# Three weight units to a transfer in four places of the ring, in place of two in six places

**Profile.** One profiled execution on the slowest core, in us unless ns is written; L12 is line 12 of the kernel. 1 busy time (PEld: TensorE's weight loads), 2 busy tenths in 40 slices (PEclk: granted clock), 3 DMA queues, 4 the chain that ended last, 5 costly groups with the idle time before them and its releaser, 6 DMA issues.

```text
span 1221.2 us, 11951 instructions; the slowest of 8 cores (1216.0 to 1221.2 us)
## 1 busy us (share of the span) xinstructions
PE 1053.7 (86%) x5050; PEld 402.6 (33%) x5050; DVE 479.7 (39%) x764; ACT 102.0 (8%) x237; POOL 37.8 (3%) x68
## 2 busy tenths in 40 slices
PE   0377899898988999999999889989999999777766
PEld 0354564747521223333332211221212223232222
DVE  5767654645520222363221110140385686611002
ACT  0000010000000110101020100020101001014001
POOL 0000000000000000000000100020101011000001
PEclk9998899899998999999999999878889999999999
DMA  9999999999999999999999999999999999999995
GB/s 292 338 339 341 343 346 338 344 340 346 348 342 345 344 342 345 343 341 344 344 344 346 339 347 341 344 320 304 343 320 342 346 341 344 344 339 347 346 342 194
DMA packets 30135, 410.27 MB, mean 336 GB/s; under 512 B 3354, under 2 KB 3866, under 8 KB 5122
## 3 DMA queue, kind: packets, MB, share of 16 engines
q1 hardware_dynamic: 30082, 409.50, 98.1%
HBM read 408.21 MB, written 1.28 MB: 335 GB/s over the span
## 4 chain that ended last, share of the span: by engine, by line
DMA 52%; PE 44%; DVE 3%; issue 1%; ACT 0%; SPq 0%; DVEq 0%; ACTq 0%
DMA raw<-weights 52%; PE bank L450 31%; PE bank L547 5%; PE bank L506 2%; PE bank L550 2%; PE bank L638 1%; PE bank L470 1%; DVE acc L891 1%; DVE acc_odd L891 1%; PE bank L519 1%; PE bank L577 0%; PE bank L599 0%; PE bank L600 0%; DVE z L1043 0%; PE bank L587 0%
## 5 line engine op out<-in xcount | busy, mean ns | idle before, releaser
L450 PE MATMUL bank<-raw,h 128*64 128x512 f32 (+2 forms) x2560 | 486.7, 629 | 14.3 <-DMA raw<-weights 11.8
L450 PEld LDWEIGHTS bank<-raw,h 128*64 128x64 f32 (+2 forms) x2560 | 104.0, 122 | 340.1 <-issue 311.7
L891 DVE SCALAR_TENSOR_TENSOR acc<-raw,cond,acc 128x512 f32<-128x512 f32 x168 | 125.7, 748 | 213.3 <-DMA raw<-weights 213.2
L547 PE MATMUL bank<-h,raw 128*128 128x256 f32 x512 | 126.3, 409 | 28.1 <-DMA raw<-weights 28.1
L550 PE MATMUL bank<-raw,h 128*128 128x512 f32 x256 | 118.2, 615 | 16.4 <-DMA raw<-weights 16.4
L891 DVE SCALAR_TENSOR_TENSOR acc_odd<-raw,cond,acc_odd 128x512 f32<-128x512 f32 x168 | 125.4, 746 | 0.0
L547 PEld LDWEIGHTS bank<-h,raw 128*128 128x128 f32 x512 | 103.9, 206 | 50.1 <-DMA raw<-weights 34.3
L450 PE MATMUL bank<-raw,o 128*18 128x512 f32 (+1 forms) x512 | 101.2, 649 | 11.3 <-DMA raw<-weights 10.7
L1070 DVE TENSOR_TENSOR products<-u,cw 128x1612 f32<-128x1612 f32 x32 | 59.7, 1866 | 81.7 <-POOL u L1179 81.7
L506 PE MATMUL bank<-raw,uc 128*64 128x512 f32 x256 | 63.8, 641 | 24.7 <-DMA raw<-weights 24.6
L506 PE MATMUL bank<-raw,h 128*64 128x512 f32 x256 | 60.8, 614 | 17.7 <-DMA raw<-weights 17.7
(11 more groups left out here) (113 smaller groups left out, 418.1 us busy)
## 6 DMA issues: line engine op xcount, KB each, us to landing
raw<-weights SPq DMA_DIRECT2D x190, 2048.0 KB, 29.6
raw<-weights SPq DMA_DIRECT2D x3, 1024.0 KB, 10.9
cached<-cached SPq DMA_DIRECT2D x4, 640.0 KB, 29.7
x<-xT SPq DMA_DIRECT2D x2, 1024.0 KB, 30.6
raw<-weights SPq DMA_DIRECT2D x2, 512.0 KB, 31.3
cw<-conf_w SPq DMA_DIRECT2D x1, 496.0 KB, 32.7
new_k<-k_own SPq DMA_DIRECT2D x1, 416.0 KB, 32.3
new_v<-v_own SPq DMA_DIRECT2D x2, 208.0 KB
```

The lines of the kernel that those rows point to most:

```text
L450: mm = pe.matmul(bank[a][side * i:side * i + hi - lo, 0:CHUNK], tokens[:, lo:hi], w[:, c, :], start=k == 0, stop=k == last)
L547: mm = pe.matmul(out[:, b * TL:(b + 1) * TL], w[:, t, at:at + P], h[:, kk, :], start=kk == 0 and b == 0, stop=kk == KD - 1 and b == 1)
L891: dve.scalar_tensor_tensor(to[:], w[:, t, :], cond[:, kk:kk + 1], to[:], ALU.mult, ALU.add)\
```

**Starting point.**

- Time, median of 3 runs: 1225.85 us
- Profiled execution: its own time: 1223.02 us
- Its span, slowest of 8 cores (others from 1216.0): 1221.2 us
- PE (TensorE matmul) busy: 1053.7 us, 86%
- DVE (VectorE) busy: 479.7 us, 39%
- ACT (ScalarE) busy: 102.0 us, 8%
- DMA moved: 410.27 MB in 30135 packets, mean 336 GB/s
- Chain that ended last: DMA 52%, PE 44%, DVE 3%, issue 1%

**Reference program.**

```python
def reference(...):
    for l in range(DEPTH):                       # DEPTH = 2
        sh_c, sc_c, gt_c = adaln(c_ctx, w_ada[l], b_ada[l])   # silu(cond) @ w_ada + b_ada
        sh_s, sc_s, gt_s = adaln(c, w_ada[l], b_ada[l])
        h_p = y_p * (1.0 + sc_c) + sh_c
        h_s = y_s * (1.0 + sc_s) + sh_s
        if l % 2 == 0:    # h @ w_in_even (2048 x 16384): q k v ga bg cg xin gb; attention and a
            ...           # short convolution, each gated; then @ w_out_even (4096 x 2048)
        else:             # h @ w_in_odd (2048 x 12288): a b g; a * sigmoid(b), 31-tap convolution,
            ...           # layer norm, swish, gate; then @ w_out_odd (4096 x 2048)
        y_p = layernorm(ALPHA * y_p + gt_c * o_p, ln_g[l], ln_b[l])
        y_s = layernorm(ALPHA * y_s + gt_s * o_s, ln_g[l], ln_b[l])
```

**Change tried.** A transfer brings three units, so a row of it is 24 KB in place of 16 KB, and the ring has four places of three units in place of six of two: twelve units in both. `N_PAIRS` falls from 192 to 128. A place is refilled when all three of its units have been used. Unit 0 keeps its own transfer and units 1 and 2 come together after it; units 381 and 382 come together, and then unit 383 in two halves.

```diff
-PAIR = 2
+PAIR = 3
 PITCH = PAIR * SLOT + P
-RAW = 6
+RAW = 4
...
                 whole = unit_landed[m % RAW]
+                end = PAIR * SLOT
                 if m == 0:
-                    pieces = ((0, SLOT, first_unit), (SLOT, 2 * SLOT, whole))
+                    pieces = ((0, SLOT, first_unit), (SLOT, end, whole))
                 elif m == N_PAIRS - 1:
-                    pieces = ((0, SLOT, whole), (SLOT, SLOT + SLOT // 2, last_unit), (SLOT + SLOT // 2, 2 * SLOT, last_half))
+                    pieces = ((0, end - SLOT, whole), (end - SLOT, end - SLOT // 2, last_unit), (end - SLOT // 2, end, last_half))
                 else:
-                    pieces = ((0, 2 * SLOT, whole),)
+                    pieces = ((0, end, whole),)
```

**After the run.** New time over old: 1.0031, so close to no change.

The changed kernel took 1228.95 us (median of 16 runs; the kernel before 1225.65 us, also 16). The ratio is 1.0031, with a 95% interval of 1.0019 to 1.0044: by the ratio 3.8 us slower. Medians are of all executions, while a ratio leaves out the few in which the cores of one die ran slower at a lower clock, so the two can differ a little. The profiled execution has a span of 1223.3 us on its slowest core, 1221.2 us before. Experiments ran on three other chips, on which the kernel before took 1221 to 1228 us; each ratio is to the kernel before on the same chip.

The account below looks back on a forecast made before the run. The prediction took the transfers of weights to bound the kernel. It summed 1225.85 + 1.5 (smaller ring) + 0.9 (later stop) + 0.3 (end) to about 1228.5 us, with a range of 1222 to 1236 us.

Parts of the forecast that it names:

- the coarser landing at the end of the weights: At the end of the weights, units 381 and 382 landing together were counted as costing 0.3 us.
- two units land together 3.0 us before the last one, but TensorE already was the later one: At the end, the reason given for only 0.3 us: TensorE, not the landing, was already what came later.
- The ring term: Around the first layer norm, refilling a place only after its last unit loses transfers: 1.5 us plus 0.9 us.
- half a unit of ring less: In the ring, one unit on average used but not refilled, in place of half a unit: 1.5 us more lost.
- a later stop: TensorE reaches its stop at the first layer norm later: another 0 to 3 us, counted as 0.9 us.
- never won back: Transfers lost behind the layer norm stay lost, because the end of the kernel waits for transfers again.
- the prediction's price: At the first layer norm, a ring effectively half a unit smaller should lose 1.5 us.
- The stretch that the prediction read: From about 795 us, the layer norm stops TensorE; then 3.5 us a unit at clock 0.81, slower than units land.
- the 7 us lost behind the layer norm: In the kernel before, transfers at 324, 302 and 328 GB/s instead of 343 lost 1.7 + 3.6 + 1.7 us.
- the rate would stay the same: In busy stretches, 24 KB rows would leave the 343 GB/s unchanged, since the DMA engines are never idle.
- the path by which a third fewer packets would make the kernel faster: Rival: 20 ns saved on every third row boundary shrinks 1200 us of transfers by some 10, to about 1216; faster 0.14.

**Why the prediction was right in size and wrong on the main cause.**

The kernel became 0.31% slower (3.8 us by the ratio), where 1228.5 us, 2.7 us more, had been forecast. That the total came out close is luck: a term that was put too low and one that may have been put too high offset each other.

**The main cause is the coarser landing at the end of the weights**, and the prediction gave it 0.3 us. With only that end put into the kernel before, the time rose by 0.29% (0.13 to 0.45%), as much as the whole change cost. With five of the last six units made to wait for one landing there, it rose by 0.83% (0.70 to 0.96%), 10.2 us where the work behind that landing gives 8.3 at full clock. In the changed kernel, with its refill at the layer norm mended, taking the old end back gave 1222.54 in place of 1225.09 us, and 0.08% of loss was left (-0.11 to 0.27%). It need not be the only cause, as is said below. The step that failed is "two units land together 3.0 us before the last one, but TensorE already was the later one": it looked at 381 and 382 alone. TensorE is not free when those land. Units 378 to 380 now come in one piece 9.15 us before the last one (three units of 3.05 us), and with the sums between them take 8.0 us; then 6.4 us more are left. So the last matmul of weights ends 5.3 us after the last landing by this account, against 3.1 before. The chains of waits show the two pieces, 14.4 and 9.2 us long behind landings that stand 3.05 us apart. A lower clock behind the wait makes it more: on the slowest core the first unit took 3.3 us in place of 1.9.

**The ring term, the largest of the prediction, is not borne out at its size, and not refuted.** It was put at 2.4 us: half a unit of ring less (1.5 us) and a later stop (0.9 us, which no run takes by itself), lost at the layer norm and "never won back". The transfers did run dry there, 49 GB/s for 4 us on two cores. One reason was sharper than an average: three units share a place, and the norm falls between the second and the third, which holds two units of ring through the stop. One wait that does the same in the kernel before made the same hole and cost 0.05% (-0.16 to 0.26%). But with that place mended, and the old end, the changed kernel's transfers sank a little later instead, to 301 GB/s on average from 820 to 850 us against 330 before the change, so in the executions profiled refilling by three lost transfers there even so. What this costs in time is less plain. A ring two units smaller cost 3.7 us (0.7 to 6.6) where the prediction's price gives 6, so half a unit is 0.9 us by the middle, and the 1.5 us lie inside the interval; its transfers by 1180 us were about 6 us behind those of a kernel with twelve units. With the old end alone back in the changed kernel 0.14% (-0.01 to 0.30%) was left. In the profiled executions the changed kernel had by 1180 us 0.8 us of transfers less than the kernel before, and in two later comparisons of kernels with the one ring and the other, 2.3 and 3.3 us less. These put the term between nothing and some 3 us, and do not settle where.

**The stretch that the prediction read was not typical.** The clock of 0.81, the 3.5 us a unit and the 7 us lost behind the layer norm come from core 5, the slowest core. Only cores 4 and 5 had that clock; on the other six it was 1.00 behind the norm, with 334 to 342 GB/s. Averaged over the eight cores the same sum gives 2.3 us. So on most cores little was lost there before the change.

**That the rate would stay the same held.** Rows of 24 KB and of 16 KB both run at 343 GB/s in the busy stretches, so the path by which a third fewer packets would make the kernel faster was not there. The Trainium skill, HBM Reference, section Specifications, puts the share of each of two cores that stream from one domain at about 358 GB/s, and has a core that streams alone at about 425. The trace agrees in kind, with 343 while the neighbour streams and 408 when it has stopped. A limit on that side is one that a longer row does not move. That is argued, and no run isolates it.

**What is not settled** is the size of the second part, the ring's. The changed kernel with the finest end of all was still 0.33% (0.21 to 0.46%, 4.1 us) slower than the kernel before, on another chip. That is as much as the whole change, and speaks against the end as the only cause. The chain explains up to 1.1 us of it by one more piece of the same kind (375 to 377 land together, with 22.4 us of work behind them in 18.3 us of transfers), and its transfers were 3.3 us behind those of a kernel with the old ring there. Why the hole at the layer norm was filled again in some executions and not in others was not found. The mean granted clock is not the missing cause: it was 0.936 with the new end alone in the kernel before, which lost 0.29%, 0.926 with the end and the place at the norm undone in the changed kernel, which lost 0.08%, and 0.935 in the kernel before on both chips.

**What to carry to other kernels.**

Where transfers set the pace, what counts at the end is the work behind each landing: for the last few groups, add up the work from each landing and compare it with the transfer time that is left, not for the last group alone. Cut the last transfers finer than the rest, over as many units as it takes for that sum to fall below. When several units share a place of a ring, look where a long stop falls among them; but price the hole by how much has been moved well after it, and by a timed run: a hole of 2 us in the stream need not be 2 us of the kernel.

**What the runs showed of the hardware.**

A core moved more while its neighbour moved little. Cores 0 and 1 of the changed kernel, the first with its weights landed, the second not, in the stretches' columns as above:

```profile
1200.00:1202.00 2.00, 2.00 (x12) 0.89 (x13) 0.00 (x0) 0.00 (x0) 0.00 (x0) 1.00 0.02 8
```

```profile
1200.00:1202.00 2.00, 2.00 (x9) 0.62 (x10) 0.00 (x0) 0.00 (x0) 0.00 (x0) 1.00 1.02 408
```

And while core 1 fell to 49 GB/s at the layer norm, core 0 moved 424:

```profile
812.00:816.00 4.00, 4.00 (x28) 0.96 (x22) 2.21 (x4) 0.00 (x0) 0.00 (x0) 1.00 1.00 424
```

So part of what one core leaves is used by the other when their stops don't coincide, which may be why the hole was filled again in some executions; no run tested that. Rows of 8 KB, three issues to a refill, ran at 340 GB/s against 343, about 1% less, while rows of 16 and 24 KB did not differ. The first unit behind the last wait took 3.68 us on core 2 of the kernel before with the new end, at a granted clock of 0.50 (the 1.2 GHz level), and 1.94 us on core 1 of the changed kernel, at 1.00 (2.4 GHz).
